# Expert rows weighted at their eviction, a constant pair matrix in the final sum, and the final scaling on GpSimd

**Trace summary.** How to read it: one execution, slowest core, us unless ns; L and a number is a source line. 1 busy time by engine, 2 the same in 40 slices (tenths; PEclk the granted TensorE clock), 3 DMA queues, 4 the chain that set the end, 5 groups by cost and what they waited for, 6 DMA issues and landing times.

```text
span 1282.5 us, 17812 instructions
## 1 busy us (share of the span) xinstructions
PE 1218.6 (95%) x7090; PEld 927.5 (72%) x7090; DVE 665.0 (52%) x925; ACT 539.6 (42%) x856; POOL 198.2 (15%) x229
## 2 busy tenths in 40 slices
PE   4999999999999999998899999999999999999996
PEld 2677877777777887897766756657677888777762
DVE  2428613222161314123577651255678888888877
ACT  4533313102173125316333342121547777778742
POOL 2112200020000010002200020000153222223230
PEclk9999999999999999999799999999979999999999
DMA  9652212264543453547799995730589999999972
GB/s 339 241 214 96 78 66 66 66 213 159 184 154 117 144 205 146 175 177 284 242 349 383 379 335 185 247 107 33 179 266 346 382 373 378 374 374 375 369 279 88
DMA packets 128779, 293.96 MB, mean 229 GB/s; under 512 B 10000, under 2 KB 10128, under 8 KB 124936
## 3 DMA queue, kind: packets, MB, share of 16 engines
q1 hardware_dynamic: 111112, 243.57, 54.2%
q0 software_dynamic: 17600, 49.44, 10.9%
HBM read 269.91 MB, written 30.42 MB: 234 GB/s over the span
## 4 chain that ended last, share of the span: by engine, by line
PE 80%; DMA 9%; ACT 4%; DVE 4%; issue 2%; POOL 1%; ACTq 0%; DVEq 0%; SPq 0%; POOLq 0%
PE psum L1035 18%; PE psum L1036 17%; PE psum L1037 17%; DMA arena<-in_cache_kv_w_dram 5%; PE psum L1023 5%; PE psum L1097 5%; DMA arena<-in_w_up_dram 2%; PE psum L1266 2%; PE psum L1432 2%; PE psum L1339 2%; PE psum L1050 1%; POOL slots_d L953 1%; ACT arena L1648 1%; PE psum L1244 1%; DVE part L2484 1%
## 5 line engine op out<-in xcount | busy, mean ns | idle before, releaser
L1035 PE MATMUL psum<-part,part 128*128 128x512 f32 (+1 forms) x1088 | 437.3, 402 | 6.4 <-DVE part L2524 2.3
L1036 PE MATMUL psum<-part,part 128*128 128x512 f32 (+1 forms) x1088 | 428.0, 393 | 0.0
L1037 PE MATMUL psum<-part,part 128*128 128x512 f32 (+1 forms) x1088 | 427.8, 393 | 0.0
L1035 PEld LDWEIGHTS psum<-part,part 128*128 128x128 f32 (+1 forms) x1088 | 218.9, 201 | 65.7 <-issue 15.4
L1037 PEld LDWEIGHTS psum<-part,part 128*128 128x128 f32 (+1 forms) x1088 | 219.0, 201 | 42.3
L1036 PEld LDWEIGHTS psum<-part,part 128*128 128x128 f32 (+1 forms) x1088 | 219.4, 202 | 38.0
L2484 DVE TENSOR_TENSOR part<-arena,part 128x2048 fp32r<-128x2048 f32 x96 | 217.6, 2289 | 33.9 <-ACT part L1883 32.7
L1883 ACT ACTIVATE part<-arena 128x2048 fp32r<-128x2048 f32 x94 | 178.6, 1919 | 44.2 <-DMA arena<-in_w_up_dram 24.9
L1648 ACT ACTIVATE arena<-psum 128x512 f32<-128x512 f32 (+4 forms) x127 | 73.3, 598 | 266.5 <-PE psum L1037 217.6
L1982 DVE TENSOR_TENSOR part<-arena,part 128x2048 fp32r<-128x2048 f32 x42 | 96.0, 2298 | 155.8 <-PE psum L1097 133.3
L1023 PE MATMUL psum<-cst,arena 128*128 128x128 f32 (+2 forms) x778 | 107.1, 282 | 30.3 <-DMA cst<-in_consts_dram 9.7
(11 more groups left out here) (301 smaller groups left out, 1096.5 us busy)
## 6 DMA issues: line engine op xcount, KB each, us to landing
arena<-in_w_in_dram SPq DMA_DIRECT2D x34, 1024.0 KB, 5.4
arena<-in_cache_kv_w_dram SPq DMA_DIRECT2D x16, 2048.0 KB, 12.3
arena<-in_w_gate_dram SPq DMA_DIRECT2D x32, 1024.0 KB, 9.5
arena<-in_w_up_dram SPq DMA_DIRECT2D x32, 1024.0 KB, 8.6
arena<-in_w_down_dram SPq DMA_DIRECT2D x32, 1024.0 KB, 10.1
arena<-in_w_ada_dram SPq DMA_DIRECT2D x8, 2048.0 KB, 8.4
arena<-in_cache_kv_w_dram SPq DMA_DIRECT2D x16, 1024.0 KB, 10.4
arena<-in_w_ada_dram SPq DMA_DIRECT2D x8, 1024.0 KB, 14.1
```

The lines of the kernel that those rows point to most:

```text
L1035: nc.tensor.matmul(out_, hi, w_hi, start=start, stop=False)
L1036: nc.tensor.matmul(out_, hi, w_lo, start=False, stop=False)
L1037: last_product[0] = nc.tensor.matmul(out_, lo, w_hi, start=False, stop=stop)
```

**Old kernel.**

- median of 3 runs: 1283.09 us (1280.27 to 1287.53)
- profiled execution, its own time: 1284.33 us
- its span: 1282.5 us
- mean granted TensorE clock: 0.983
- busy PE / DVE / ACT / POOL: 95% / 52% / 42% / 15%
- chain that ended last: PE / DMA / ACT / DVE / POOL: 80% / 9% / 4% / 4% / 1%
- DMA moved: 293.96 MB, 229 GB/s mean

**Task.**

```python
weights = jax.nn.softmax(e_top, axis=-1) * g_prob          # two weights per token
hg = jnp.einsum('nd,edf->nef', x, w_gate)
hu = jnp.einsum('nd,edf->nef', x, w_up)
act = (jax.nn.silu(hg) * hu).astype(jnp.float32) * combine[:, :, None]
y = jnp.einsum('nef,efd->nd', act.astype(x.dtype), w_down)
...
x = x + gt2[:, None, :] * hier_moe(h, w_rg, b_rg, w_re, b_re, w_gate, w_up, w_down)
y_prompt = rmsnorm_mod(hp, normf_g, shp, scp)   # x * rsqrt(mean(x^2) + EPS) * gain * (1 + scale) + shift
```

**Change tried.** Every expert's eviction is now scaled by `dest_w`, the weight column of the places of its own rows, so it waits for the load of these places too. The weights are gone from the final matmuls: `pair_sum` (128 x 64, the even columns of the identity plus the odd ones) adds partitions 2j and 2j+1. `yd` is read back with consecutive rows on consecutive partitions, so two matmuls of 64 output rows each give the 128 tokens of a tile. The multiplication of x by the final gain goes from VectorE to GpSimd, and ScalarE takes the square root with the 1/D and EPS inside, in place of a VectorE step before it.

```diff
-                pool.dma_start(yg[0:n, i, :, :], yd[2 * i * P:2 * (i * P + n), :].rearrange("(p k) n -> p k n", k=2)
+                pool.dma_start(yg[:, i, 0:2 * n // P, :], yd[2 * i * P:2 * (i * P + n), :].rearrange("(h p) n -> p h n", p=P)
                                ).then_inc(yg_in[i], 16)
+            for i in range(TILES):
+                n, s = ROWS[i], i // 4
+                pool.wait_ge(x2_done, i + 1)
+                nc.gpsimd.tensor_tensor(yg[0:n, i, 0, :], x1[0:n, i, :], mod[0:n, 1, s, :], ALU.mult).then_inc(x2_scaled, 1)
...
-                    nc.tensor.matmul(u, spread[0:n, 0, i, 0:n], yg[0:n, i, 0, cols], start=True, stop=False)
-                    nc.tensor.matmul(u, spread[0:n, 1, i, 0:n], yg[0:n, i, 1, cols], start=False, stop=False)
+                    for h in range(2 * n // P):
+                        nc.tensor.matmul(psum[64 * h:64 * h + 64, LAST_BANKS[i][c], :], pair_sum, yg[:, i, h, cols],
+                                         start=True, stop=False)
                     if i == 0:
                         pe.wait_ge((y0_out, y1_out)[c], rounds * (2 * PAIRS) + 1)
-                    nc.tensor.matmul(u, spread[:, 2, i, 0:n], yb[:, 1, cols], start=False, stop=True).then_inc(y_gathered, 1)
+                    nc.tensor.matmul(u, spread[:, i, 0:n], yb[:, 1, cols], start=False, stop=True).then_inc(y_gathered, 1)
...
-            def result(par, done, after, scale=1.0):
+            def result(par, done, after):
                 act.wait_ge(y_out[par], after * 16)
+                act.wait_ge(dest_in[par], after * 16)
                 for c, (filled, out_) in enumerate(((y0_filled, y0_out), (y1_filled, y1_out))):
                     act.wait_ge(filled, done + 1)
                     nc.scalar.activation(yb[:, par, c * CH:(c + 1) * CH], psum[:, 5 + c, :], ACT.Copy,
-                                         scale=scale).then_inc(out_, 1)
+                                         scale=dest_w[:, par, :]).then_inc(out_, 1)
...
-            act.wait_ge(dest_in[1], rounds * (PAIRS * 16))
-            result(1, last, rounds * PAIRS, last_w)
+            result(1, last, rounds * PAIRS)
+            act.wait_ge(spread_done, 1)
...
-                act.wait_ge(var3, i + 1)
-                nc.scalar.activation(rs[0:n, i:i + 1], rs[0:n, i:i + 1], ACT.Sqrt).then_inc(sqrt3, 1)
+                act.wait_ge(sq3, i + 1)
+                nc.scalar.activation(rs[0:n, i:i + 1], ss[0:n, i:i + 1], ACT.Sqrt, scale=1.0 / D,
+                                     bias=eps_col[0:n, :]).then_inc(sqrt3, 1)
...
+            own(V.memset(eps_col, EPS))
+            V.tensor_tensor(pair_sum, c_("ident")[:, 0::2], c_("ident")[:, 1::2], ALU.add)
             for i in range(TILES):
-                for k, w in enumerate((w1, w2)):
-                    V.tensor_scalar(spread[:, k, i, :], c_("ident"), w[:, i:i + 1], None, ALU.mult)
-                ins = V.tensor_scalar(spread[:, 2, i, :], c_("iota"), float(P * i), last_tok, ALU.add, ALU.is_equal)
+                ins = V.tensor_scalar(spread[:, i, :], c_("iota"), float(P * i), last_tok, ALU.add, ALU.is_equal)
...
-                dve.wait_ge(x2_done, i + 1)
-                own(V.tensor_tensor(y, x, mod[0:n, 1, s, :], ALU.mult))
...
                 dve.wait_ge(sqrt3, i + 1)
+                dve.wait_ge(x2_scaled, i + 1)
```

More of the change, by code:

```diff
@@ L363, in build @@
         dest_u = stat[:, 586:592].bitcast(U32).rearrange("p (b n) -> p b n", b=2)
-        last_w = stat[:, 586:592].rearrange("p (b n) -> p b n", b=2)[:, 1, 2:3]
+        dest_w = stat[:, 586:592].rearrange("p (b n) -> p b n", b=2)[:, :, 2:3]
         last_tok = stat[:, 632:633]
@@ L397, in build @@
         yg = at(0, TILES, 2, D)
-        spread = at(TILES * 2 * D, 3, TILES, P)
+        spread, pair_sum = at(TILES * 2 * D, TILES, P), at(TILES * 2 * D + TILES * P, P // 2)
+        eps_col = stat[:, 634:635]
         junk_end = at(3 * SLOT, D)
@@ L450, in build @@
             "at_filled", "at_hi", "at_lo", "y0_filled", "y1_filled", "y0_out", "y1_out", "e_hi", "e_lo"))
-        sq3, var3, sqrt3, y_done, y_final = (sem(n) for n in ("sq3", "var3", "sqrt3", "y_done", "y_final"))
+        sq3, sqrt3, y_done, y_final = (sem(n) for n in ("sq3", "sqrt3", "y_done", "y_final"))
         yg_in = [sem(f"yg_in{i}") for i in range(TILES)]
-        x2_done, y_zero, y_zeroed, spread_done, y_gathered, y_gated = (sem(n) for n in (
-            "x2_done", "y_zero", "y_zeroed", "spread_done", "y_gathered", "y_gated"))
+        x2_done, x2_scaled, y_zero, y_zeroed, spread_done, y_gathered, y_gated = (sem(n) for n in (
+            "x2_done", "x2_scaled", "y_zero", "y_zeroed", "spread_done", "y_gathered", "y_gated"))
         pool_turn = sem("pool_turn")
@@ L2593, in _ @@
                     last_norm(i - 1)
[L2594 to L2597, removed]
 _INS = ["x_prompt", "x_sample", "cache_kv_w128", "cache_kv_w512", "cache_kv_w2048", "c_prompt", "c_sample", "w_ada",
```

**Predicted.** The prediction took ScalarE, VectorE and TensorE to set the expert loop at 18.2 us per expert, tied by the change to GpSimd's chain. It summed 12.5 + 12 - 4.5 = 20 us more: 1303 us, range 1290 to 1316.

**Effect.** Change in run time: +1.5%.

The changed kernel takes 1304.04 us (median; 1301.32 to 1304.79), the kernel before beside it 1284.06 us. The ratio is 1.015, 95% interval 1.0128 to 1.0173: 20 us slower. The profiled execution has a span of 1302.2 us, against 1282.5.

What follows compares the result with a forecast made beforehand.

Steps and rivals of the forecast that it cites:

- The first term: At expert 0's eviction: waiting for its places and weights stops the loop, 12.5 us lost.
- The other two: Expert loop: 0.85 us more for each of 14 experts, 12 us; end of the kernel: 4.5 us gained.
- a quieter DMA: At expert 0: less DMA load may land the two slot loads sooner, leaving 12.5 of some 15 us.
- The ring: Expert loop: scatter waits for eviction, eviction for places; GpSimd's 18.4 us cycle becomes 19.7, or about 18.4 with earlier loads.
- the comparison with 18.2: Expert loop: ring of 18.4 to 19.7 us set against 18.2 per expert, charging 0.85 for 14 experts, 12 us.
- The end: Final sum and norm: pair matrix worth 5 us, VectorE loses a 1.2 us multiplication per tile, GpSimd slower; 4.5 gained.

Runs made afterwards that it cites:

- the places first: The changed kernel with each expert's places loaded ahead of the fetch three experts on: 1291.81 us; with the final gain multiplication also back on VectorE: 1288.54 us.

**Why the prediction was right, and which of its terms was not.**

Forecast were 1303 us and measured 1304.04, with 12.5 us lost at the first eviction, 12 in a slower loop and 4.5 gained at the end. The first term is what was measured. The other two were wrong by 7 to 8 us each, in opposite directions, and cancelled: that the sum came out within 1 us is luck.

**The main cause** of the measured outcome is that each expert's eviction waits for the load of its places and weights. GpSimd issues this load behind the fetch of a list three experts on and its gather. The wait added to the kernel before, with nothing else changed, costs 13.9 us (ratio 1.0108, 1.0086 to 1.0129). Taken out of the changed kernel, with the evictions unscaled and the rest kept, it leaves 1.0005 (0.9995 to 1.0014). Before, the scatter alone needed the places, and ran 14 to 16 us behind the end of the eviction for every expert but the last that is scattered, at no cost.

**The first eviction: 12.5 us forecast, 12.4 measured.** It starts at 985.79 in place of 973.41. The forecast came from the old trace: the places had been issued at 982.75 and the scatter that needs them ran at 988.56. The slot list and the places have to land one after the other, and nothing in the change moves their issue. That alone gives some 15 us; the forecast took off 2.5 for a quieter DMA, a size that it didn't derive, and the traces bear it out. Before, the places were issued at 982.75, and the scatter followed 5.8 us later; the DMA engines were 84% busy in between. In the changed kernel the loop stood still, the engines were 29% busy, and the eviction started 3.5 us after the issue (982.30 to 985.79). With the places issued ahead of the list (975.13), while the engines were fully busy, it took 5.2 us, and the eviction came at 980.36.

**The loop: 12 us forecast, 4.4 measured, all of it in the two bodies after the stall.** The prediction closed a ring (eviction, scatter, fetch, places, eviction) of 18.4 to 19.7 us against a loop of 18.2 per expert and charged 0.85 for each of 14. The ring exists: ScalarE waits for the places before the evictions of experts 2 to 13, 23.7 us in all. But the evictions of experts 2 and 14 are 221.0 us apart before and 220.6 after, 18.4 an expert, and 221.1 and 219.9 in the two kernels with the places first, where the ring is gone. What ScalarE waited for in the kernel before in this stretch (1010 to 1240 us; us in total, times, longest):

```profile
ACT part L1883 <- DMA arena<-in_w_up_dram: 19.6, 20, 1.6
ACT part L1883 <- DMA arena<-in_w_down_dram: 17.1, 12, 2.0
ACT part L1892 <- PE psum L1570: 13.1, 13, 2.9
```

With 5.0 us in smaller rows that is 54.8 us. In the changed kernel ScalarE has no wait for weights there: 23.7 us for places and 31.5 for TensorE, 55.2 in all. The step that failed is the comparison with 18.2: this is a mean over 14 experts and contains the quick first two (16.2 and 18.0 us). From expert 2 on the loop took 18.4 already, and waits for places and for TensorE replaced ones for weights. DMA engines are about fully busy there with and without the change. The times of engines from 1020 to 1220 us (length, then PE, PEld, DVE, ACT and POOL busy, granted clock, DMA share, GB/s), first before and then after:

```profile
1020.00:1220.00 200.00, 199.40 (x915) 159.40 (x914) 173.36 (x110) 155.23 (x131) 54.49 (x43) 1.00 1.03 374
```
```profile
1020.00:1220.00 200.00, 195.75 (x903) 157.30 (x902) 170.24 (x109) 151.58 (x129) 42.09 (x42) 1.00 1.02 370
```

The 4.4 us come, by the traces, from two things (0.8 more arises between experts 14 and 15, unexplained). The body behind the stall, from eviction 0 to eviction 1, takes 18.3 us in place of 16.2, and TensorE runs its first matmuls at the lower clock. TensorE's timeline of the changed kernel:

```profile
992.20 0.79 PE L1040 MATMUL psum<-part,part 128*128 128x512 f32 x1 [16.24 <-DVE part L2492]
992.79 0.63 PE L1041 MATMUL psum<-part,part 128*128 128x512 f32 x1
993.22 0.63 PE L1042 MATMUL psum<-part,part 128*128 128x512 f32 x1
```

They start 0.43 us apart, in the rest of the loop 0.23: the granted clock is 0.50 from 992.2 to 996.5 us and 1.00 from 997 us on, so 1.2 GHz in place of 2.4, after 16.24 us without work. Ten matmuls at this pace are the 2 us. With the places first TensorE was idle for 9.24 us and restarted at the lower clock as well. The next body takes 20.3 us in place of 18.0, and ends in a wait of 2.07 us for the places; there the ring does cost, for with the places first this body takes 18.3 and 18.5 us. A loop in which two chains are nearly equal can't be charged for the difference of their means.

**The end: 4.5 us gain forecast, 2.5 us loss measured.** The step that failed is "VectorE loses a 1.2 us multiplication per tile, but GpSimd takes longer for it behind the last tile". It charged GpSimd's slowness once, behind the last tile; GpSimd's multiplication holds VectorE up in four of the five tiles. The 7.0 us between forecast and measurement are three parts. VectorE's hold-up is 3.0: from its first operation on a tile to the end of its last it takes 30.94 us, and 27.98 with the multiplication by the gain moved back to VectorE alone. Another 2.2 lie behind VectorE's last operation, where the changed kernel has 5.8 us and the one with the multiplication moved back 3.55, like the one before. The remaining 1.8 are a forecast too high: pair matrix and new square root bring 2.7 us, not 4.5. Against the kernel before, VectorE's stretch is only 0.7 us longer (30.94 against 30.24) and starts 0.5 us sooner after the last eviction, so nearly all of the 2.5 us lost is the extra time behind VectorE's last operation, whose mechanism stays open. VectorE and, below it, GpSimd in the third tile of the changed kernel:

```profile
1277.06 1.28 DVE L2583 TENSOR_TENSOR arena<-psum,arena 128x512 f32<-128x512 f32 x2
1278.37 1.22 DVE L2585 TENSOR_TENSOR arena<-arena 128x1024 f32<-128x1024 f32 x1
1279.52 0.15 DVE L2592 RECIPROCAL arena<-arena 128x1 f32<-128x1 f32 x1
1279.70 3.40 DVE L2593 SCALAR_TENSOR_TENSOR arena<-arena 128x1024 f32<-128x1024 f32 x1
1283.03 1.27 DVE L2583 TENSOR_TENSOR arena<-psum,arena 128x512 f32<-128x512 f32 x2
```
```profile
1279.67 2.35 POOL L1012 TENSOR_TENSOR arena<-arena 128x1024 f32<-128x1024 f32 x1 [3.62 <-DVE arena L2585]
```

GpSimd starts 0.03 us ahead of VectorE and ends at 1282.02; VectorE ends 1.08 us later. So in such a tile VectorE saved 1.2 us of multiplication and lost 2.1 of waiting: 5.97 us (1277.06 to 1283.03), against 5.3 before. It isn't a wait for GpSimd's product: that wait stands ahead of the reciprocal, and the product that this operation reads was done at 1276.06. With GpSimd's product thrown away and VectorE making its own the operation was still 3.05 us long, and with the gain on VectorE alone it was 1.28, with an end of 33.6 us in place of 38.8. The Trainium skill, SBUF — State Buffer, section "Who interferes with whom", says that a VectorE instruction with two SBUF inputs and a GpSimd instruction that reads SBUF contend, the later one being blocked for the whole instruction of the other, and that outside its two-port modes a VectorE instruction with at most one SBUF input isn't touched. The traces agree on both: the long operation, with two inputs in SBUF, ended 1.08 us behind GpSimd's; with the multiplication on both engines, where VectorE's came first, GpSimd's took 3.38 us in place of 2.35; and VectorE's product with an input in PSUM at 1269.60 us took its usual 0.69 us beside GpSimd's first multiplication (1269.57 to 1271.93). The kernel before held the warning: in its first norm a VectorE addition of 1.23 us took 3.30 beside the same GpSimd operation.

```profile
109.90 1.23 DVE L2110 TENSOR_TENSOR arena<-arena 128x1024 f32<-128x1024 f32 x1
111.04 0.81 DVE L2109 TENSOR_SCALAR arena<-arena 128x1024 f32<-128x1024 f32 x1
111.89 3.30 DVE L2110 TENSOR_TENSOR arena<-arena 128x1024 f32<-128x1024 f32 x1
```
```profile
111.21 2.88 POOL L854 TENSOR_TENSOR arena<-arena 128x1024 f32<-128x1024 f32 x1 [42.58 <-DVE arena L2110]
```

The pair matrix did its part: TensorE needs 4.13 us a tile in place of 5.15 (two column halves of 2.07, in place of six matmuls of 0.86), and 20.2 us for all five in place of 26.5. But VectorE took 5.3 us a tile before, more than TensorE, so most of that was off the path. With the gain back on VectorE the end is 2.7 us shorter than before (33.6 against 36.3), which is what pair matrix and new square root are worth together; no run separates them.

**What stays open.** By their traces the places first bring 6.8 us, and 5.0 with the gain on VectorE (1293.6 to 1288.6); by the ratios 13.5 and 5.4. The traces explain the smaller ones. The cause of the extra 2.2 us at the end is open too.

**What to carry to other kernels.**

Before an operation is made to wait for a load that another engine issues, look up when that load lands in the old trace: the lag of a helper engine costs nothing until something on the path waits for it. A helper engine's loads that are needed first belong first in its queue. Where an engine is relieved of work by another, check a row in which the two already run side by side, and compare a new chain with the pace of the stretch that it joins, not with the mean of the loop.

**What the runs showed of the hardware.**

- Each of the four kernels in which GpSimd multiplies at the end has 5.7 to 5.8 us between VectorE's last operation and the end of the span (1296.41 to 1302.2 in the changed kernel), the other four 3.5 (1279.04 to 1282.5 before). Moving the multiplication back to VectorE takes the difference away. The last store lands 3.1 us after its issue in both, and nothing in the trace fills the extra 2.2 us: no run shows by what mechanism they arise.
- Two half-width matmuls (64 of 128 output rows, 512 columns, f32) and one full one take 2.07 us a column half, against 2.58 for three full ones (0.86 each). That leaves 1.21 us for the two halves, more than one full matmul and less than two: they overlap in part.
- GpSimd's 1.5 KB loads of lists and places take 6.1 us to land in the median from 960 to 1240 us, before and after the change alike, with the DMA engines about fully busy for most of that time; the fastest took 2.5 and 2.9 us.
- The eviction with its scale in memory takes 0.67 to 0.69 us, with a constant 0.57 to 0.60.
